# A two-layer mixer and expert kernel: a ring of 18 weight slots, more head buffers, and expert copies moved between the mixer's loads

### What is the reference?

```python
D_MODEL = 1024; BATCH = 8; SEQ = 2048; DEPTH = 2
N_EXPERTS = 64; TOP_K_IN_GROUP = 2; D_EXPERT = 512; MOE_BLOCK = 128

def hybrid_mixer(xn, ...):
    proj = xn @ w_in                      # q, k, v of 3 head groups x 4 heads, pool input u, two gates
    y_attn = dilated_attention_mixture(q, k, v, rel_bias) @ w_proj_attn   # dilations 1, 4, 16
    y_pool = multiscale_pool(u, pool_w, pool_scale) @ w_proj_pool
    g = jax.nn.sigmoid(gates).reshape(B, S, N_BRANCHES, D)
    y = g[:, :, 0] * y_attn + g[:, :, 1] * y_pool
    return y @ w_out

def hierarchical_moe(xn, ...):            # top-1 of 8 groups, then top-2 of its 8 experts
    ...                                   # rows sorted by expert, padded to blocks of 128
    def expert_block(args):
        xb, e = args
        h = jax.nn.silu(xb @ w_gate_e[e]) * (xb @ w_up_e[e])
        return h @ w_down_e[e]
    ...
    return out                            # sum of the two weighted expert rows of each token

def reference(x, ...):
    h = x
    for l in range(DEPTH):
        h = h + hybrid_mixer(rmsnorm(h, norm_mix_g[l]), ...)
        h = h + hierarchical_moe(rmsnorm(h, norm_ffn_g[l]), ...)
    return rmsnorm(h, norm_final_g)
```

### What was edited?

- The ring has 18 slots, six sets of three, and over blocks use it like main blocks; their own three buffers and the clearing of these are gone. All six sets are loaded before the stage. The first over block comes after the seventh main block and they are spread over the rest.
- hA has 8 buffers instead of 4 and yA 6 instead of 3. The next norm's first 8 h tiles, its first weights (`pool_first`) and 6 tiles of expert rows are issued during the end of the expert stage. Stores of h and of the output are issued by ScalarE.
- The third head group's weights (wqkv) have a buffer of their own and are loaded at the start of the mixer.
- 14 experts are copied instead of 16 (42 copies), and 8, 10, 9 and 15 of them stand between the mixer's loads where 6, 12, 18 and 12 stood.
- At the start two x tiles are loaded ahead of the constants, and all but one of the first weight loads wait for the eighth x tile.
- The router's large tables lie elsewhere, VectorE waits for the stores of the normalised rows before it writes them, and several semaphores are merged.

```diff
-NSLOT = 15
+NSET = 6
 NXE, NYE, LOOK = 8, 8, 6
-COPIED = tuple(range(3, 64, 4))
+NHA, NYA = 8, 6
+COPIED = tuple(range(7, 63, 4))
...
-    hA = [at("hA%d" % i, [128, D], F32, G_ + 4096 * i) for i in range(4)]
-    yA = [at("yA%d" % i, [128, 2, D], BF16, G_ + 16384 + 4096 * i) for i in range(3)]
+    hA = [at("hA%d" % i, [128, D], F32, G_ + 4096 * i) for i in range(NHA)]
+    yA = [at("yA%d" % i, [128, 2, D], BF16, SB + 4096 * i) for i in range(NYA)]
...
-    wqkv = [at("wqkv%d" % i, [128, 8, 768], BF16, W_ + 12288 * i) for i in range(2)]
+    wqkv = [at("wqkv%d" % i, [128, 8, 768], BF16, (W_, W_ + 12288, WP + 8192)[i]) for i in range(3)]
...
-    A6 = [W_, W_ + 4096, W_ + 8192, W_ + 12288, SA, SA + 4096]
+    A6 = [SA + 4096 * i for i in range(6)]
...
-    SLOT += [W_ + 8192 * i for i in range(3)]
-    wslot = [at("ws%d" % i, [128, 4096], BF16, SLOT[i]) for i in range(NSLOT)]
-    wov = [at("wov%d" % i, [128, 4096], BF16, SB + 8192 * i) for i in range(3)]
+    SLOT += [SB + 8192 * i for i in range(3)] + [W_ + 8192 * i for i in range(3)]
+    wslot = [at("ws%d" % i, [128, 4096], BF16, SLOT[i]) for i in range(3 * NSET)]
...
     for ex_ in range(64):
         blocks.append(("main", ex_, ex_))
-        if ex_ % 2 == 1 and ex_ // 2 < NOV:
-            blocks.append(("over", ex_ // 2, 64 + ex_ // 2))
+        if ex_ >= NSET and over < NOV and (ex_ - NSET + 1) * NOV >= (over + 1) * 54:
+            blocks.append(("over", over, 64 + over))
+            over += 1
...
     def act_square(e, l, tt):
...
+        if l == 1:
+            e.dma_start(out=h1_d[tt * 128:(tt + 1) * 128, :], in_=hA[tt % NHA][:]).then_inc(sem("h1s%d" % (tt % NHA)), 16)
...
     def pool_first(e, l):
+        if l == 1:
+            e.wait_ge(sem("down1"), last_of_set(5) + 1)
         pool_qkv(e, l, 0)
+        if l == 0:
+            e.wait_ge(sem("hA%d" % (NHA - 1)), 16)
+        else:
+            e.wait_ge(sem("down1"), last_of_set(0) + 1)
         e.dma_start(out=wpp[:].rearrange("p g n -> p (g n)"), in_=w_pp_d[l]).then_inc(sem("wpp"), 16)
         pool_qkv(e, l, 1)
...
     def pool_mixer(e, l):
...
+        pool_qkv(e, l, 2)
         e.wait_ge(sem("xn_tp"), (l + 1) * NT)
...
-        e.dma_start(out=wpa[:].rearrange("p j n -> p (j n)"), in_=w_pa_d[l]).then_inc(sem("wpa"), 16)
-        pool_copies(e, l, 0, 6)
-        projected(e, l, ("v", 0, 15))
-        pool_qkv(e, l, 2)
-        pool_copies(e, l, 6, 18)
+        pool_copies(e, l, 0, 8)
         projected(e, l, ("v", 1, 19))
         e.dma_start(out=wu[:].rearrange("p c n -> p (c n)"), in_=w_u_d[l]).then_inc(sem("wu"), 16)
-        pool_copies(e, l, 18, 36)
+        pool_copies(e, l, 8, 18)
+        projected(e, l, ("v", 2, 16))
+        e.dma_start(out=wpa[:].rearrange("p j n -> p (j n)"), in_=w_pa_d[l]).then_inc(sem("wpa"), 16)
+        pool_copies(e, l, 18, 27)
         e.wait_ge(sem("pv"), l * 48 + 48)
         e.dma_start(out=wo[:].rearrange("p c n -> p (c n)"), in_=w_out_d[l]).then_inc(sem("wo"), 16)
         projected(e, l, ("o", 3))
-        for m in range(4):
-            pool_weight(e, l, m)
-        pool_copies(e, l, 36, NCOPY)
+        for n in range(4):
+            pool_weight(e, l, n // 3, n % 3)
+        pool_copies(e, l, 27, NCOPY)
         e.wait_ge(sem("copy"), 16 * (l + 1) * NCOPY)
         e.wait_ge(sem("pb"), (l + 1) * 32)
-        for m in range(4, 12):
-            pool_weight(e, l, m)
+        for n in range(4, 15):
+            pool_weight(e, l, n // 3, n % 3)
...
+        e.wait_ge(sem("wout"), 2 * NT * (l + 1))
+        for j in range(2):
+            pool_weight(e, l, 5, j)
...
+        pool_weight(e, l, 5, 2)
...
     def pool_experts(e, l):
...
         e.wait_ge(sem("wix"), l + 1)
-        for m in range(12, NSLOT):
-            pool_weight(e, l, m)
-        pool_over_weights(e, l, 0)
         for i in range(NBLK + 2):
             if i + LOOK < NBLK:
                 pool_rows(e, l, i + LOOK)
-            if i < NBLK and blocks[i][0] == "main":
+            if i + NSET < NBLK:
                 for j in range(2):
...
+                    e.wait_ge(sem("gate_mm" if j == 0 else "up_mm"), l * NBLK + i + 1)
+                    pool_weight(e, l, i + NSET, j)
...
+            if l == 0 and i == last_of_set(0) + 1:
+                pool_first(e, 1)
...
+    def sp_ahead(e, l):
+        e.wait_ge(sem("down1"), l * NBLK + last_of_set(0) + 1)
...
+        e.wait_ge(sem("down1"), l * NBLK + last_of_set(1) + 1)
+        for tt in range(4):
+            sp_h(e, l + 1, tt)
+        e.wait_ge(sem("up_mm"), l * NBLK + last_of_set(2) + 1)
+        for tt in range(4, NHA):
+            sp_h(e, l + 1, tt)
+        for i in range(NYE):
+            e.wait_ge(sem("ys%d" % i), 16 * (l + 1) * len(range(i, NBLK, NYE)))
+        for tt in range(NYA):
+            sp_y(e, l, tt)
```

More of the change, by code:

```diff
@@ L199, in build @@
     pws = at("pws", [128, 4, 128], BF16, M_ + 10240)
-    hA = [at("hA%d" % i, [128, D], F32, G_ + 4096 * i) for i in range(4)]
-    yA = [at("yA%d" % i, [128, 2, D], BF16, G_ + 16384 + 4096 * i) for i in range(3)]
-    xnb = [at("xnb%d" % i, [128, D], BF16, G_ + 28672 + 2048 * i) for i in range(2)]
+    hA = [at("hA%d" % i, [128, D], F32, G_ + 4096 * i) for i in range(NHA)]
+    yA = [at("yA%d" % i, [128, 2, D], BF16, SB + 4096 * i) for i in range(NYA)]
+    xnb = [at("xnb%d" % i, [128, D], BF16, 2048 * i) for i in range(2)]
     wgt = at("wgt", [128, 2, 8, D], BF16, G_)
@@ L300, in build, with block_slot, last_of_set, w_loaded @@
     bc = lambda ap2, n: ap2.unsqueeze(2).to_broadcast([128, NT, n])
-    def wview(m):
-        return wslot[m % NSLOT][:].rearrange("p (c n) -> p c n", c=4 if m % 3 == 2 else 8)
     blocks = []
+    over = 0
     for ex_ in range(64):
         blocks.append(("main", ex_, ex_))
-        if ex_ % 2 == 1 and ex_ // 2 < NOV:
-            blocks.append(("over", ex_ // 2, 64 + ex_ // 2))
+        if ex_ >= NSET and over < NOV and (ex_ - NSET + 1) * NOV >= (over + 1) * 54:
+            blocks.append(("over", over, 64 + over))
+            over += 1
+    assert over == NOV
     NBLK = len(blocks)
-    place = {b[2]: i for i, b in enumerate(blocks)}
+    def block_slot(i, j):
+        return 3 * (i % NSET) + j
+    def last_of_set(k):
+        return max(range(k, NBLK, NSET))
     def block_weight(i, j):
[L314 to L320, removed]
+        return wslot[block_slot(i, j)][:].rearrange("p (c n) -> p c n", c=4 if j == 2 else 8)
+    def w_loaded(l, i):
+        return 16 * (l * len(range(i % NSET, NBLK, NSET)) + i // NSET + 1)
     ENGINES = ("pe", "act", "dve", "pool", "sp")
@@ L365, in pe_pp @@
             for cc in range(8):
-                t = e.matmul(out=bk[0:rows, 0:256], lhsT=xnT[:, cc, tsl], rhs=wqkv[a % 2][:, cc, 512:768],
+                t = e.matmul(out=bk[0:rows, 0:256], lhsT=xnT[:, cc, tsl], rhs=wqkv[a][:, cc, 512:768],
                              start=(cc == 0), stop=(cc == 7))
@@ L613, in wait_weight @@
     def wait_weight(e, l, i, j):
[L614 to L618, removed]
+        e.wait_ge(sem("ws%d" % block_slot(i, j)), w_loaded(l, i))
     def pe_down(e, l, i):
@@ L840, in act_final @@
     def act_final(e):
-        for p in range(8):
+        for p in range(9):
             for tt in (2 * p, 2 * p + 1):
-                e.wait_ge(sem("hsum"), NT + tt + 1)
-                e.activation(out=xnb[tt % 2][:], in_=hA[tt % 4][:], func=AF.Square, accum_out=ssq[:, tt:tt + 1]).then_inc(sem("ssq"), 1)
-            act_root(e, 2, p)
+                if p < 8:
+                    e.wait_ge(sem("hsum"), NT + tt + 1)
+                    e.activation(out=xnb[tt % 2][:], in_=hA[tt % NHA][:], func=AF.Square, accum_out=ssq[:, tt:tt + 1]).then_inc(sem("ssq"), 1)
+            if p < 8:
+                act_root(e, 2, p)
+            for tt in (2 * p - 2, 2 * p - 1):
+                if p > 0:
+                    e.wait_ge(sem("fin"), tt + 1)
+                    e.dma_start(out=out_d[tt * 128:(tt + 1) * 128, :], in_=hA[tt % NHA][:]).then_inc(sem("h1s%d" % (tt % NHA)), 16)
     def act_program(e):
@@ L909, in dve_norm @@
     def dve_norm(e, l):
[L910 to L915, removed]
         e.wait_ge(sem("gv"), 16 * (2 * l + 1))
@@ L930, in dve_norm @@
             dve_xn(e, l, 2 * p + 1)
+            if p == 1:
+                e.wait_ge(sem("pwf"), 16 * (l + 1))
+                if l == 0:
+                    e.wait_ge(sem("scales"), 32)
+                for g in range(4):
+                    e.tensor_scalar(out=pws[:, g, :], in0=pwf[:, g, :], scalar1=pscale[:, l * 4 + g:l * 4 + g + 1], scalar2=None,
+                                    op0=ALU.mult).then_inc(sem("pws"), 1)
         dve_xnT(e, l, 15)
@@ L962, in dve_merge_w @@
         e.wait_ge(sem("ov"), l * 48 + 32 + 4 * c + 4)
-        for g in range(2):
-            e.wait_ge(sem("mo%d" % g), 16 * (l * 4 + c + 1))
+        e.wait_ge(sem("mo"), 32 * (l * 4 + c + 1))
         ngc = ng1[:, c % 2 * 4:c % 2 * 4 + 4, :]
@@ L1099, in dve_router @@
         e.wait_ge(sem("logit_out"), (l + 1) * NT)
```

(113 more changed lines are left out.)

75 lines of the change are left out of this document (37 added, 38 removed).

### Where does the old version spend its time?

The page is one execution under the profiler, slowest core; times in us unless marked ns, Lnnn a source line. Parts: engine busy times, 40 slices in busy tenths (PEclk is TensorE's granted clock), DMA queues, the critical chain, the costliest instruction groups (busy, mean ns, idle before and its releaser), DMA issues.

```text
span 4214.6 us, 60206 instructions; the slowest of 8 cores (4161.9 to 4214.6 us)
## 1 busy us (share of the span) xinstructions
PE 2515.1 (60%) x22544; PEld 1762.0 (42%) x22544; DVE 1079.0 (26%) x2081; ACT 892.5 (21%) x1637; POOL 966.7 (23%) x1129
## 2 busy tenths in 40 slices
PE   3885859654556556567158575985555655655630
PEld 1442424443444444445035342444444444444520
DVE  2242535441111111111233252555111111111122
ACT  2332312101111111112132241210111211221221
POOL 0000000213333333333210000020333333333322
PEclk9897879767888888889578787996788888888875
DMA  6657798639999999995665778981999999999924
GB/s 138 111 102 121 134 150 168 162 59 200 192 199 193 201 193 200 194 200 131 190 156 101 119 126 125 167 175 77 171 189 204 188 206 190 201 196 198 213 84 162
DMA packets 169735, 683.41 MB, mean 162 GB/s; under 512 B 62000, under 2 KB 78512, under 8 KB 115184
## 3 DMA queue, kind: packets, MB, share of 16 engines
q0 software_dynamic: 120112, 565.92, 72.2%
q1 hardware_dynamic: 49344, 113.66, 8.5%
HBM read 1470.59 MB, written 196.87 MB: 396 GB/s over the span
## 4 chain that ended last, share of the span: by engine, by line
DMA 51%; PE 35%; issue 6%; DVE 3%; ACT 3%; POOL 1%; POOLq 1%; SPq 0%; DVEq 0%; ACTq 0%
DMA wov<-w_gate_e,wix 27%; PE ps_S L654 9%; PE ps_B L654 5%; DMA wb_scr<-w_gate_e 5%; PE ps_S L629 5%; DMA wb_scr<-w_up_e 5%; DMA wb_scr<-w_down_e 4%; PE ps_S L505 4%; DMA yA<-y_scr 3%; PE ps_B L532 3%; DMA mo_scr<-obf 2%; PE ps_B L358 2%; ACT xeT L827 2%; PE ps_B L555 1%; DMA out<-hA 1%
## 5 line engine op out<-in xcount | busy, mean ns | idle before, releaser
L654 PE MATMUL ps_S<-xeT,wov 128*128 128x128 bf16 x3968 | 346.8, 272 | 595.2 <-DMA wov<-w_gate_e,wix 590.7
L654 PEld LDWEIGHTS ps_S<-xeT,wov 128*128 128x128 bf16 x3968 | 338.8, 133 | 602.8 <-issue 602.8
L1230 DVE TENSOR_TENSOR hw<-sil,ps_S 128x512 bf16<-128x512 f32 x128 | 88.0, 687 | 1439.0 <-PE ps_S L654 1044.9
L654 PE MATMUL ps_S<-xeT,ws 128*128 128x128 bf16 x4224 | 273.6, 222 | 163.6 <-ACT xeT L827 103.5
L654 PEld LDWEIGHTS ps_S<-xeT,ws 128*128 128x128 bf16 x4224 | 249.3, 114 | 182.3 <-issue 181.7
L831 ACT ACTIVATE sil<-ps_S 128x512 f32<-128x512 f32 x128 | 76.6, 598 | 1062.1 <-PE ps_S L654 800.4
L654 PE MATMUL ps_B<-xeT,ws 128*128 128x128 bf16 x3968 | 231.7, 219 | 94.6 <-ACT xeT L827 94.6
L1346 POOL DMA_INDIRECT xe<-xt_scr,xix x190 | 201.5, 1060 | 296.5 <-DVE xix L1199 239.3
L654 PEld LDWEIGHTS ps_B<-xeT,ws 128*128 128x128 bf16 x3968 | 223.7, 113 | 101.2 <-issue 101.2
L358 PE MATMUL ps_B<-xnT,wqkv 128*128 128x512 bf16 x768 | 211.3, 427 | 88.3 <-DVE xnT L907 50.4
L1336 POOL DMA_DIRECT2D ws<-w_down_e x96 | 53.7, 559 | 884.6 <-PE ps_S L629 860.0
(11 more groups left out here) (197 smaller groups left out, 3688.8 us busy)
## 6 DMA issues: line engine op xcount, KB each, us to landing
ws<-w_gate_e POOLq DMA_DIRECT2D x96, 1024.0 KB
ws<-w_up_e POOLq DMA_DIRECT2D x96, 1024.0 KB
ws<-w_down_e POOLq DMA_DIRECT2D x96, 1024.0 KB
ws<-wb_scr POOLq DMA_DIRECT2D x96, 1024.0 KB
wb_scr<-w_gate_e POOLq DMA_DIRECT2D x32, 1024.0 KB, 11.2
wb_scr<-w_up_e POOLq DMA_DIRECT2D x32, 1024.0 KB, 11.5
wb_scr<-w_down_e POOLq DMA_DIRECT2D x32, 1024.0 KB, 10.4
hp_scr<-hE SPq DMA_DIRECT2D x32, 512.0 KB, 9.1
```

The lines of the kernel that those rows point to most:

```text
L654: t = e.matmul(out=bank(n)[:, fc * 128:(fc + 1) * 128], lhsT=w[:, c, fc, :], rhs=xeT[k][:, c, :], start=(c == 0), stop=(c == 7))
L1230: e.tensor_tensor(out=hw[k][:], in0=sil[k][:], in1=bank(up_bank(i) + 1), op=ALU.mult).then_inc(sem("hw"), 1)
```

### How long did it take before?

| | us |
|---|---|
| time before, median of 3 (4210.89 to 4238.26) | 4211.6 |
| the profiled execution, its own time | 4215.97 |
| its span on the slowest core (4161.9 to 4214.6) | 4214.6 |
| TensorE busy | 2515.1 |
| GpSimd, VectorE, ScalarE busy | 966.7, 1079.0, 892.5 |

### What was expected?

The prediction took the DMA engines to bound the expert stages. Savings of 52 + 44 + 45 + 55 + 25 = 221 us, with 15 us set against them, gave 4005 us, range 3945 to 4085.

### What happened to the run time?

New time over old: 0.9262, so faster.

| | before | after |
|---|---|---|
| time, median (4 runs each), us | 4211.25 (4208.08 to 4238.26) | 3936.07 (3895.17 to 3968.89) |
| ratio to before, 95% interval | 1 | 0.9262 (0.9205 to 0.9319) |
| span of the profiled execution, slowest core, us | 4214.6 | 3932.6 |
| TensorE busy, us | 2515.1 | 2649.0 |

The change took 7.4% off. The median is that of four runs, two of which were slow ones, with a lower granted clock on the cores of one die, while the ratio goes by fast runs alone.

A forecast was written before the change was run, and what follows sets the result against it.

The forecast's parts named there:

- The wrong step: Mixer, before the output projection: its weight load, with 27 instead of 36 copies ahead, issues some 22 us earlier; 44 us together.
- The second wrong step: Output projection and router: 15 copies and 11 loads crowd behind the output weights, and the router waits for stores; 15 us lost.
- loads ahead: Expert stages: 18 instead of 12 loads in place beforehand, 32 us per layer, taken as 26; together 52 us saved.
- The expert stages are bound by the DMA engines: Two expert stages: DMA engines 100% busy at 198 GB/s, TensorE busy 63 of a hundred us; one load worth 5.3 us.
- the over blocks' own buffers: Expert stages: turning the overflow experts' three buffers into ring slots removes no bytes, as their loads stand in a full queue.
- The start: Kernel start: first x tiles ahead of the constants and other weights held back save some 25 of the first 42 us.
- the layer boundary: Between layers: more buffers and h tiles fetched ahead bring over 10 us a tile to 7.5; 45 us saved.
- the end: Kernel end: more buffers and tiles fetched ahead bring over 10 us a tile to 6.5; 55 us saved.
- The rival that did not happen: Expert stages: dead overflow blocks hold ring slots, DMA dry 3 us in 190 blocks, 570 us lost, about 4560; slower 0.03.

### Why the kernel became faster, and why the prediction was wrong

**The main cause.** The kernel became 7.4% faster chiefly because the mixer's weight loads no longer stand behind copies in GpSimd's program order. Before, 18 copies stood ahead of the load of the pooling input's weights and 36 ahead of the output projection's, each copy waiting for the one before it and taking 8 to 18 us, and TensorE stood idle for those two loads, 85.6 and 89.1 us over both layers on core 0, and 70.7 and 80.7 on the mean of the 8 cores. The mixer's two stages shrank by 146.0 us of the 280.4 that the traces differ by. Moving the copies alone, in the kernel before, took 155 us off (ratio 0.9636); putting them back in the changed kernel cost 127 us (ratio 0.9564 instead of 0.9262). The rest of the gain is the layer boundary and the end (101.1 us), the expert stages (81.3) and the start (22.4), less the 70.5 that the output projection and the router lost.

The Trainium skill's page "DMA: Bandwidth & Descriptors" says, in its section "Anatomy of one DMA — SWDGE (gpsimd) path", that the DMA engines do not wait on semaphores and that a wait happens on the issuing sequencer. The trace agrees: the load of the pooling input's weights left at 356.8 us with 18 copies ahead of it and at 205.5 us with 8, and landed 15 us after its issue there and 12 to 16 us here: what it waited for lay ahead of the issue.

**The wrong step: the mixer was taken to have one such wait, and only half of it was counted.** The forecast put 44 us on the output projection's weights alone: it saw TensorE idle 44.5 us a layer, took 23.5 of that for the load itself, and so assumed that the load could be issued only where the idle time began. In the changed kernel it is issued 65 us ahead of its first use and hides whole. The wait for the pooling input's weights, 42.8 us a layer, was left out altogether, though the diff moved 10 copies from ahead of that load and the chain went from copy to copy from 232 to 550 us, which says that most of the stage ran at the copies' pace. With both waits at full size the term would have been 85.6 + 89.1 = 175 us by core 0, the slowest, and 70.7 + 80.7 = 151 us by the mean of the 8 cores, against 146.0 measured on the same mean: nearly the whole idle time came back.

**The second wrong step: what crowds behind.** The forecast put 15 us on the stage of output projection and router for copies and loads crowding there; it lost 70.5. It named the right suspects and had no size for them. It also took the loads to stand where the DMA engines are nearly idle. That is so in the router (59 GB/s in its slice of 105 us before), but 11 of the loads are issued during the output projection, where the slices before read 168 and 162 GB/s.

What grew is ScalarE's wait for the stores of the normalised rows: 74.5 and 70.5 us a layer on the mean of the 8 cores against 38.4 and 34.8 before, about as much more as the stage lost (37.3 and 33.2). The tile view of xt_scr, core 0, layer 0's stage, says who waited, how long and how often; before:

```profile
  ACT xtk L793: 42.1, 3
DMA to landing us min/median/max: 2.1/8.6/25.0
```

After:

```profile
  ACT xtk L795: 72.5, 4
DMA to landing us min/median/max: 2.9/10.2/33.8
```

Copies alone do not do this. In the kernel before with only its copies moved, which are 21 instead of 12 in that stage, no ring load is issued between the start of the output projection and the last of these stores, and the same view reads:

```profile
  ACT xtk L793: 35.0, 3
DMA to landing us min/median/max: 4.4/8.6/16.1
```

The copies wait for each other, so there is one in flight. That run's stage took 334.1 us against 335.3 in layer 0: the output projection became 11.6 us shorter, and the router 10.4 us longer, because GpSimd's clearing of buffers had moved into it and held up a VectorE instruction, 12.7 us instead of 0.18 on core 0.

The loads issued without a wait between them do it. With the last six loads of the changed kernel moved into the router, so that eight instead of 11 leave in a row beside the stores, ScalarE waited 57.9 and 56.4 us and the two stages were 24.6 and 18.8 us shorter. Not all of this is the loads: the changed kernel's trace has a granted clock of 0.84 and 0.86 in the output projection, and TensorE is busy there for 231 and 226 us instead of 214. A run on the same chip as that with the loads moved, which has all 18 loads of the changed kernel in its places and its copies in the old ones (clock 0.89 and 0.90, TensorE busy 217 us), is 17.4 and 12.4 us longer in this stage, and loses 30.1 and 26.8 us against the kernel before. So some 57 of the 70.5 us stand without the lowest clock; that the other 13 are the clock is an estimate. As a whole kernel the one with the loads moved is 45 us faster than the changed one by its ratio, 0.9156 (0.9104 to 0.9208) against 0.9262 (0.9205 to 0.9319), with intervals that just touch.

With these loads moved the stage is still 12.7 and 14.4 us a layer longer than before, and the cause of that stays open. All of it lies in the output projection (269.3 and 268.7 us against 256.4 and 254.1), where ScalarE waits 20 us longer for the stores than before although eight loads stand beside them in both. The clock is not the cause, as TensorE is busy for 214 to 215 us there in both. Three of the eight loads before read the bfloat16 scratch and all eight now read float32; no run changed that alone. The router's new wait for the stores shows only where all 18 loads leave ahead of it, as in the changed kernel, whose router is 5.8 and 5.7 us longer than before (layer 0, core 0: 6.9 us of wait).

The Trainium skill's page "DMA: Bandwidth & Descriptors", in its section "Issuing engines are not separate DMA queues", says that DMAs from ScalarE, SyncE and GpSimd end on the same 16 DMA engines and interleave. The trace agrees: SyncE's store of 256 KB took up to 33.8 us to land beside GpSimd's 11 loads, and at most 16.1 us in the run whose ring loads left after the last store (core 0, layer 0).

**The right step with its size too small: loads ahead.** The forecast gave six more loads in place before the experts 26 us a layer, 32 less 6 for a refill that starts later. Issuing those six loads only at the start of the expert stage made it 35.8 and 33.5 us longer than issuing them in the router, so nothing was to be taken off the 32. The stage shrank by 40.5 and 40.8 us.

**The right steps.** The expert stages are bound by the DMA engines, 198 GB/s before and 204 after in the same 100 us, and the over blocks' own buffers hardly mattered although they filled 27% of the chain: with the six loads issued at the start of the expert stage, that stage was 6 and 13 us shorter than in the kernel before with only its copies moved, on the same chip, and this is all that the ring's new form was worth. The start (22.4 us for 25), the layer boundary (46.8 for 45) and the end (54.3 for 55) came out near the forecast. GpSimd's waits for expert rows, whose loads had waited for one of three buffers, fell from 102.8 to 50.8 us at the boundary and from 115.3 to 47.2 us at the end (core 0). Over the traces' two sums, 102 us too little in the mixer and 29 in the expert stages, against 55 too little loss at the output projection, make the 74 us between 206 and 280.4, with 1.5 us the other way from the start, the boundary and the end. That errors of both signs partly cancelled is luck.

**The rival that did not happen.** Dead over blocks holding ring slots never let the DMA engines run dry: on the slowest core their busy share was 0.96 to 1.03 in each of the 20 stretches of 100 us from 900 to 1900 and from 2800 to 3800 us.

### What carries over to other kernels?

Where a slow, serial background stream (here copies of about 10 us, each waiting for the last) shares a program-ordered issuer with loads that compute needs, every load inherits the stream's position: list all the loads behind it, not just the one whose wait is longest, and price each at its full idle time if its buffer is free earlier than the idle time begins. A chain that runs from one background transfer to the next for hundreds of microseconds says that the stage is paced by the stream, while a chain through a transfer under engines that are busy at full rate anyway (the over blocks' weights) says little of what removing it brings. Loads issued ahead in a row belong where the DMA engines are idle, not beside small stores that an engine waits for. And when a transfer moves in an engine's program order, look at what moves with it: here the clearing of buffers behind it landed beside work that it held up.

### What I had not expected of the hardware

One copy after another beside the output projection was free, while ring loads issued in a row stretched the stores of 256 KB beside them. Over all cores and both layers the longest store took 17.0 us with copies alone beside it, 29.2 us beside the eight loads of the kernel before, 34.6 us beside the eight of the run with six loads moved into the router, and 36.2 us beside the 11 of the changed kernel. So three loads more hardly made the longest store longer; they made more stores long: 5 to 7 of the 16 in layer 0 took over 15 us, where it was 3 in the run with eight and 2 to 4 in the kernel before. It was not the bytes moved in the whole stage that told them apart: on core 0 that stage moved 158 GB/s in the run with 21 copies and took 337.7 us, and 129 GB/s in the changed kernel, where it took 385.1 us.

A VectorE conversion of 128x32 elements from float32 to int32, 0.18 us long elsewhere, took up to 15.8 us while GpSimd cleared buffers in SBUF, and ended within 0.1 us of the clearing. The other VectorE instructions of that stretch, just ahead of the conversion, ran beside the clearing at their usual length (1.22 us for the 128x1024 reduction at 771.79 us on core 0, as before).
